# One decoder step on eight cores: the cached attention's scores and softmax one head later among the prompt's heads

## The diff under test

The sample's new scores move on TensorE from head 0 to head 1, and the eight pages' scores from heads 0 and 1 to heads 1 and 2. On VectorE and ScalarE the work on them moves one head later too: the small products and the new keys' sum to head 1, the pages' sum and the minimum to head 2, the exponential, reciprocal and coefficients to head 3. `keep_gate(0)` stays in head 2 on ScalarE and so stands ahead of the exponential. No instruction is added or removed.

```diff
--- before.py
+++ after.py
@@ -755,10 +755,11 @@
                 if h < 3:
                     upto_gate(2 * h + 3)
                 if h == 2:
+                    keep_gate(0)
+                if h == 3:
                     act.wait_ge(d_low, 1)
                     nc.scalar.activation(p_dec[0:ROWS], p_dec[0:ROWS], ACT.Exp, bias=dec_min[0:ROWS], scale=-1.0,
                                          accum_out=dec_sum[0:ROWS]).then_inc(d_exped, 1)
-                    keep_gate(0)
             upto_gate(8)
             z_hi(0)
             upto_gate(9)
@@ -1125,7 +1126,7 @@
                     upto_gate(2 * h + 2)
                     coefficients(h + 2)
                     upto_gate(2 * h + 3)
-                if h == 0:
+                if h == 1:
                     n = HR * TDEC
                     dve.wait_ge(s_scored, 1)
                     nc.vector.tensor_tensor(sc_s[0:TDEC], ps[0:TDEC, 7, 0:n], decay_s[0:TDEC], ALU.mult).then_inc(s_weighed, 1)
@@ -1135,12 +1136,12 @@
                     dve.wait_ge(past_in, 16)
                     dve.wait_ge(d_new, 1)
                     steps.mark(nc.vector.tensor_tensor(p_dec[:, PAST:KEYS], ps[:, 7, n:n + TDEC], bias_dec[:, PAST:KEYS], ALU.add))
-                if h == 1:
+                if h == 2:
                     dve.wait_ge(d_scored, PAGES)
                     steps.mark(nc.vector.tensor_tensor(p_dec[0:ROWS, 0:PAST], wide(2, ROWS), bias_dec[0:ROWS, 0:PAST], ALU.add))
                     steps.wait()
                     nc.vector.tensor_reduce(dec_min[0:ROWS], p_dec[0:ROWS], AX_X, ALU.min).then_inc(d_low, 1)
-                if h == 2:
+                if h == 3:
                     dve.wait_ge(d_exped, 1)
                     steps.mark(nc.vector.reciprocal(dec_rec[0:ROWS], dec_sum[0:ROWS]))
                     steps.wait()
@@ -1581,11 +1582,11 @@
             for h in range(4):
                 turn_weights(h)
                 scores(h + 2)
-                if h == 0:
+                if h == 1:
                     pe.wait_ge(q_built, 2)
                     new_scores()
-                if h < 2:
-                    for g in range(4 * h, 4 * h + 4):
+                if 1 <= h < 3:
+                    for g in range(4 * h - 4, 4 * h):
                         score_page(g)
                 if h < 3:
                     gate(2 * h + 2)
```

## The computation

```python
def split_inputs(x, w_in):
    qa, ka, va, qr, kr, vr, gr, ga, gb = jnp.split(x @ w_in, IN_OFFSETS, axis=-1)
...
def diff_attention(q, k, v, q_pos, k_pos, lam):
    s = jnp.einsum('bqhmd,bkhmd->bhmqk', q, k, preferred_element_type=jnp.float32) * (DA_HEAD_DIM ** -0.5)
    dist = jnp.abs(q_pos[:, None] - k_pos[None, :]).astype(jnp.float32)
    bias = -alibi_slopes()[:, None, None] * dist
    s = jnp.where(causal, s + bias[:, None], -jnp.inf)
    p = jax.nn.softmax(s, axis=-1)
    a = p[:, :, 0] - lam * p[:, :, 1]
    return jnp.einsum('bhqk,bkhd->bqhd', a, v)
...
    
    k_past = cache_k[l][page_table].reshape(n_dec, PAST_LEN, DA_HEADS, 2 * DA_HEAD_DIM)
    k_all = jnp.concatenate([k_past, ka.astype(k_past.dtype)], axis=1)
    oa = diff_post(diff_attention(qa, k_all, v_all, q_pos_s, k_pos_s, lam), da_subln_g[l], lam_init)
    s_new, o_r = retention_chunk(state_ret[l], qr, kr, vr)
    ob = ret_post(o_r, gr)
...
    m = jax.nn.sigmoid(ga) * (oa @ w_pa) + jax.nn.sigmoid(gb) * (ob @ w_pb)
```

## Baseline

| | |
|---|---|
| time, median of 3 runs | 816.16 us (815.69 to 816.38) |
| the profiled execution | 817.39 us, span 815.3 us on the slowest core (cores 808.2 to 815.3) |
| mean granted clock of the cores | 0.977 to 0.982 |
| TensorE busy | 767.1 us, 94% |
| VectorE busy | 416.8 us, 51% |
| ScalarE busy | 345.1 us, 42% |
| GpSimd busy | 89.7 us, 11% |
| HBM read | 132.34 MB, 164 GB/s over the span |
| chain that ended last | PE 84%, DVE 8%, DMA 4%, ACT 3% |

### One profiled run, no edit

The page is one execution under the profiler, slowest core; times in us unless marked ns, Lnnn a source line. Parts: engine busy times, 40 slices in busy tenths (PEclk is TensorE's granted clock), DMA queues, the critical chain, the costliest instruction groups (busy, mean ns, idle before and its releaser), DMA issues.

```text
span 815.3 us, 13300 instructions; the slowest of 8 cores (808.2 to 815.3 us)
## 1 busy us (share of the span) xinstructions
PE 767.1 (94%) x5726; PEld 679.3 (83%) x5726; DVE 416.8 (51%) x510; ACT 345.1 (42%) x475; POOL 89.7 (11%) x58
## 2 busy tenths in 40 slices
PE   5999999999999999999899998789999988699995
PEld 5999999999999999999799985558899744366653
DVE  4432323333323422333676465554433859889986
ACT  5422222222222221212544445444453866578873
POOL 0000000000000000000343565020010015200000
PEclk9999999999999999999899999899999989899998
DMA  8422221222222222222323649873695999779970
GB/s 257 167 104 105 104 101 55 104 104 86 71 104 104 104 105 76 87 107 95 114 94 128 83 143 312 279 258 129 171 237 205 292 343 307 270 250 335 345 257 14
DMA packets 25802, 134.62 MB, mean 165 GB/s; under 512 B 4992, under 2 KB 6528, under 8 KB 11724
## 3 DMA queue, kind: packets, MB, share of 16 engines
q1 hardware_dynamic: 22576, 123.55, 45.6%
q0 software_dynamic: 2592, 9.18, 3.9%
q10 hardware_dynamic: 576, 1.05, 0.5%
HBM read 132.34 MB, written 1.43 MB: 164 GB/s over the span
## 4 chain that ended last, share of the span: by engine, by line
PE 84%; DVE 8%; DMA 4%; ACT 3%; issue 1%; ACTq 0%; SPq 0%
PE ps L378 57%; PE ps L401 16%; PE ps L1478 4%; DVE w_lo L334 4%; DMA w_raw<-in_gr 2%; ACT w_hi L331 2%; PE ps L1498 1%; PE ps L1501 1%; DMA w_raw<-in_qr 1%; DMA xT<-in_x 1%; PE ps L1536 1%; PE ps L1563 0%; PE ps L1459 0%; PE ps L1397 0%; ACT square L809 0%
## 5 line engine op out<-in xcount | busy, mean ns | idle before, releaser
L334 DVE TENSOR_TENSOR w_lo<-w_raw,w_hi 128x1024 fp32r<-128x1024 f32 x150 | 188.6, 1264 | 208.2 <-ACT w_hi L331 208.0
L331 ACT CAST w_hi<-w_raw 128x1024 fp32r<-128x1024 f32 x152 | 158.4, 1047 | 154.0 <-PE ps L378 114.8
L378 PE MATMUL ps<-xh,w_hi 128*128 128x258 f32 (+1 forms) x896 | 184.7, 288 | 11.0 <-DVE w_lo L920 8.6
L378 PE MATMUL ps<-xl,w_hi 128*128 128x258 f32 (+1 forms) x896 | 183.0, 286 | 0.0
L378 PE MATMUL ps<-xh,w_lo 128*128 128x258 f32 (+1 forms) x896 | 182.8, 286 | 0.0
L378 PEld LDWEIGHTS ps<-xh,w_hi 128*128 128x128 f32 x896 | 140.7, 192 | 11.4 <-DVE xl L917 8.5
L378 PEld LDWEIGHTS ps<-xl,w_hi 128*128 128x128 f32 x896 | 141.6, 192 | 0.0
L378 PEld LDWEIGHTS ps<-xh,w_lo 128*128 128x128 f32 x896 | 140.8, 192 | 0.0
L334 DVE TENSOR_TENSOR w_lo<-w_late,w_hi 128x1024 fp32r<-128x1024 f32 x62 | 75.8, 1248 | 11.0 <-ACT w_hi L331 10.8
L331 ACT CAST w_hi<-w_late 128x1024 fp32r<-128x1024 f32 x66 | 68.2, 1048 | 19.6 <-PE ps L401 16.9
L378 PE MATMUL ps<-hh,w_hi 128*128 128x258 f32 x352 | 71.1, 283 | 0.0
(11 more groups left out here) (284 smaller groups left out, 955.4 us busy)
## 6 DMA issues: line engine op xcount, KB each, us to landing
w_raw<-in_up SPq DMA_DIRECT2D x29, 1024.0 KB, 5.2
w_raw<-in_down SPq DMA_DIRECT2D x15, 1024.0 KB, 5.1
w_late<-in_up SPq DMA_DIRECT2D x13, 1024.0 KB, 7.5
w_late<-in_down SPq DMA_DIRECT2D x8, 1024.0 KB, 12.0
w_raw<-in_ka SPq DMA_DIRECT2D x4, 1024.0 KB, 5.3
w_raw<-in_qa SPq DMA_DIRECT2D x4, 1024.0 KB, 4.9
w_raw<-in_gr SPq DMA_DIRECT2D x4, 1024.0 KB, 13.2
w_raw<-in_ga SPq DMA_DIRECT2D x4, 1024.0 KB, 6.2
```

The lines of the kernel that those rows point to most:

```text
L331: nc.scalar.copy(high, raw).then_inc(hi_split, 1)
L334: nc.vector.tensor_tensor(low, raw, high.bitcast(F32), ALU.subtract).then_inc(lo_split, 1)
L378: mm = nc.tensor.matmul(ps[:, bank + half, 0:c.stop - c.start], a, m[:, c], start=first and pas == 0, stop=last and pas == 2)
```

## Expected

TensorE with its in-order queue was taken as the bound, the rest chained to it. Terms 4.9 - 2 + 1.1 - 1.2 gave 2.8 us saved; forecast 813.3 us, between 811.2 and 815.9.

## Timing with the edit

The edit hardly moved the run time (-0.33%).

The changed kernel takes 813.85 us (median of 10 runs, 812.27 to 815.35) beside 816.36 us for the kernel before (10 runs): a ratio of 0.9967, with a 95% interval of 0.9957 to 0.9976. That is 2.5 us less by the medians, 2.0 to 3.5 by the interval, and close to the forecast of 813.3 us. In some executions the cores of one die run at a lower granted clock whatever the kernel, so the ratios leave such executions out, and in the last pair of experiments, where this befell cores 4 to 7 in every execution, only cores 0 to 3 are compared.

A forecast was written before the change was run, and what follows sets the result against it.

The forecast's parts named there:

- the sum behind it: Head 0 to the first mix: 4.9 - 2 + 1.1 - 1.2 = 2.8 us gained, carried to the end.
- Two gate pieces fill part of the gap, and head 1 comes 4.9 us earlier: TensorE's wait for the copied query: pieces 2 and 3 fill 2.8 us, 4.4 us remain, head 1 starts 4.9 us ahead.
- The slow clock then costs about 2 us: Behind the remaining gap: page matmuls meet the slow clock again, costing about 2 us more in the now earlier stretch.
- A lead of 3 us at the next heads: Heads after head 1 on TensorE: put 3 us ahead of the kernel before.
- The gate's sum gains 1.1 us and the wait before the first mix takes 1.2 more than it frees: Gate sum without the exponential ahead gains 1.15 us; a new 2.5 us first-mix wait exceeds the old ones by 1.2.

The follow-up runs named there:

- the last pair of experiments: The changed kernel again, and the kernel before with gate pieces 2 and 3 first and gate's sum ahead of the exponential: 836.36 and 835.25 us, beside 839.71 before.

## Looking back

### Why the time came out as forecast, and where the sum behind it did not

The kernel went from 816.36 to 813.85 us (ratio 0.9967, 0.9957 to 0.9976); forecast were 813.3 us, in a range of 811.2 to 815.9. The main cause of the gain is that TensorE idles less between head 0 and head 4 of the prompt: its waits there fell from 8.2 to 5.3 us and its time at the half clock from 9.0 to 4.7 us (means of the 8 cores), and the stretch from 54.6 to 50.5 us. What does most is work put into the wait for the copied query: with two gate pieces ahead of that wait and nothing else moved, the stretch took 50.8 us.

Two other runs divide the 4.1 us of the change. With nothing but the gate's sum copied ahead of the exponential, the step from head 3 to the first mix fell by 1.2 us. With the sum, minimum and exponential of the cached scores put back one head earlier, the stretch was 1.8 us longer. The 1.1 us that remain fall to the cached scores one head later on TensorE; this is a remainder and not a measurement, and as small as what an unedited step moved between two executions.

The spans of all cores bear the stretch out. Means of the eight cores, and what they and the stretch gained:

| kernel | mean span, us (executions) | gain | gain of the stretch |
|---|---|---|---|
| before | 812.5 (20) | | |
| gate's sum first, alone | 811.4 (9) | 1.1 | 2.4, of which 1.2 where it was edited |
| changed, softmax work in its old heads | 810.3 (6) | 2.2 | 2.3 |
| gate pieces first, alone | 809.4 (9) | 3.1 | 3.8 |
| changed | 807.9 (12) | 4.6 | 4.1 |
| changed, gap filled | 807.2 (4) | 5.3 | 5.3 |

The changed kernel ran in another series than the rest; the one execution of the kernel before whose spans were kept from that series has a mean of 812.1 us, which would make its gain 4.2.

**Two gate pieces fill part of the gap, and head 1 comes 4.9 us earlier: right.** Head 1 came 5.1 us earlier, counted from head 0. The weight load that ScalarE waits for did not land earlier, and TensorE still waited 3.6 us before head 1 (4.4 forecast), where it had waited 4.5 us for the query before.

**The slow clock then costs about 2 us: right, and shown.** Head 1 took 9.2 us in the mean. With three matmuls that nobody reads put into the gap and nothing else changed, the granted clock in head 1 was 1.00 on seven of eight cores and it took 7.15 us there; that kernel took 810.59 us. The Trainium skill, in "TensorE: Matmul & The Clock Gate", section "What's actually happening", has the array at half rate by default and released by activity, on a grid that runs free of the kernel; by that rule nearly equal gaps can cost one core more than another, and the trace agrees: behind gaps of 3.5 and 3.6 us head 1 took 8.7 us on one core and 10.3 on another.

**A lead of 3 us at the next heads: right at head 2, wrong at head 3; this is the term that was mis-sized.** The lead was 2.7 us at head 2 and 1.5 us at head 3. The sum counted head 1's lead as saved, but part of it was page work only put off. The first 64 page matmuls went from head 0 to head 1, and the second 64, 1.95 us, from head 1 to head 2, whose step grew from 5.56 to 6.78 us; it grew by less than 1.95 because a wait of 0.6 us before head 3 went away. Core 0 before, core 3 after:

```profile
528.62 1.95 PE L1536 MATMUL ps<-k_page,q_rows 128*32 128x128 f32 x64
```

```profile
533.40 1.96 PE L1537 MATMUL ps<-k_page,q_rows 128*32 128x128 f32 x64
```

With the gate pieces put first and the page work left in head 0, head 2 came 4.4 us earlier and head 3 3.7; that kernel alone reached 814.49 us, a ratio of 0.9960.

**The gate's sum gains 1.1 us and the wait before the first mix takes 1.2 more than it frees: the first right, the second wrong in sign.** With the order on ScalarE changed alone the wait for the gate's sum fell from 3.01 to 1.88 us. In the changed kernel it vanished from TensorE's matmuls, and the new wait before the first mix was 1.7 us where 2.5 was forecast. From head 3 to the first mix 1.8 us were gained where the sum had -0.1. Its 1.2 us do not follow from its own figures either: 2.5 us of new wait exceed what is left of the old one, 3.01 less 1.15, by 0.6. The forecast saw what the sum and the minimum would stand in front of, but not what they no longer stood in front of: head 4's minimum, for which ScalarE waited 4.5 us before and 2.3 after, and behind which it keeps the gate's sum. The line of the kernel before, core 0:

```profile
539.35 0.69 ACT L708 ACTIVATE p_sb<-ps,small 128x512 f32<-128x512 f32 x1 [4.45 <-DVE small L1062]
```

With that VectorE work put back into its old heads ScalarE waited 6.0 us for that minimum, and the stretch took 52.3 us instead of 50.5.

**A full clock in the first mix was not in the sum.** It is worth 0.8 us: the step from the first mix to the matmuls on `p_dec` fell from 5.04 to 4.26 us, with a granted clock of 1.00 where core 0 had 0.76 before. With the gap before it down from 3.0 us to 1.7, nothing was slow behind it on any of the eight cores. A shorter gap alone did not ensure this: with only the gate's sum moved the gap was 1.9 us, and the mix was still slow on five of eight.

So the steps do not add up to the forecast: the sum had 1.5 us too much of lead at head 3, 1.9 too little at the gate's sum and the mix, and lacked 0.8 us of clock. The stretch gained 4.1 us where the sum had 2.8. That the time came within 0.6 us of the forecast was partly luck, since the measured time in turn gained less than the stretch.

**What stays open.** The stretch gained 4.1 us and the mean core 4.2 to 4.6, but the measured time 2.5. The time is that of the slowest core, which lay 3.6 us above the mean in the changed kernel and 3.1 in the kernel before; that accounts for 0.5. The kernel before took 816.36 us in the series of the changed kernel and 817.57 in that of the other runs, and its spans were kept from only one execution of the first, so where the rest lies is not shown. It does not belong to the change as such: on cores 0 to 3 of another chip the mean core gained 4.2 us and the slowest of the four 5.2. Why the kernel with a filled gap has a slowest core so close to the mean (1.9 us) is not settled either; it ran 4 times.

### What to carry to other kernels

When work is moved from before a wait to behind it, price its return in the step where it lands: a lead at the next milestone is a saving only once the same work has been done on both sides. When an operation moves on a helper engine, follow both what it now delays and what it used to delay; the second paid more here. Filling a wait with work that is ready was worth more than also putting the waiting work off: with the gate's sum first in both, the kernel with two gate pieces moved gained 5.4 us on the mean of four cores and the change 4.2. A short gap that cannot be filled with work may be worth filling with matmuls whose result nobody reads. Where the time is that of the slowest of eight cores, the mean of all spans shows differences that the time hides.

### What the runs showed of the hardware

Three matmuls more, 2.74 us of TensorE with no use, kept the granted clock behind them at 1.00 on seven of eight cores. This shortened the stretch by 1.2 us and the mean span by 0.8; the measured time was 3.3 us shorter, of which this explains only a part. How much a gap costs in clock differs between cores of one execution: in the changed kernel a gap of 2.5 us was followed by no time at the half clock (1.2 GHz), gaps of 3.1 to 3.6 us by 3.5 us of it on three cores and 6.8 on a fourth, gaps of 4.3 us by 6.8 to 7.0. With the three matmuls in the gap, one core of eight still had 3.5 us of it behind 1.8 us of idle time, and two with 1.9 and 2.0 us had none.
